# Low-rank products of decay and of a in three single-pass parts instead of whole float32 products

## The edit

The two token-side tiles (96 x 256 each) become one tile `tl2`, and once, at the start of the stage, ScalarE writes its high part `tlh` and VectorE its low part `tll`. The two weight tiles of a unit become one tile `wa2`; in every unit ScalarE writes its high part `wah` behind its first fill, and VectorE its low part `wal` behind its own first fill. Each product is then three fp32r products of 256 columns. TensorE's wait for the weights' transfer moves to ScalarE.

```diff
+        low_rank = sem("low_rank")
...
-        tlw = mb("tlw", [LORA_W, T])
-        tla = mb("tla", [LORA_A, T])
+        tl2 = mb("tl2", [LORA_W, 2, T])
+        tlw, tla = tl2[:, 0, :], tl2[:, 1, :]
...
-        w2s = mb("w2s", [LORA_W, P])
-        a2s = mb("a2s", [LORA_A, P])
+        wa2 = mb("wa2", [LORA_W, 2, P])
...
+            tlh, tll = tb("tlh", [LORA_W, 2, T], F32R), tb("tll", [LORA_W, 2, T], F32R)
+            wah, wal = tb("wah", [LORA_W, 2, P], F32R), tb("wal", [LORA_W, 2, P], F32R)
...
                 fill(1)
-                pe.wait_ge(lora_in, 32 * u + 32)
                 after(V, "sk")
-                mm(ps[:, 0, 0:T], w2s[:], tlw[:])
-                E.step("lora", mm(ps[:, 0, T:2 * T], a2s[:], tla[:]))
+                for i in range(2):
+                    o = ps[:, 0, i * T:(i + 1) * T]
+                    mm(o, wah[:, i, :], tlh[:, i, :], True, False)
+                    mm(o, wah[:, i, :], tll[:, i, :], False, False)
+                    last = mm(o, wal[:, i, :], tlh[:, i, :], False, True)
+                E.step("lora", last)
                 chunk(3, 0)
...
                 fill(1)
+                act.wait_ge(lora_in, 32 * u + 32)
+                fn("wh", wah[:], wa2[:])
 
                 after(E, "tr1")
...
                 fill(1)
+                after(A, "wh")
+                tt("wl", wal[:], wa2[:], wah[:].bitcast(F32), ALU.subtract)
                 after(A, "cv")
                 shift(2, "v", 1, 0)
...
             def _(act):
+                nc.scalar.activation(tlh[:], tl2[:], ACT.Copy).then_inc(low_rank, 1)
                 mix_act(act, 0, False, True)
...
             def _(dve):
+                dve.wait_ge(low_rank, 1)
+                nc.vector.tensor_tensor(tll[:], tl2[:], tlh[:].bitcast(F32), ALU.subtract)
                 mix_dve(dve, 0, False, True)
```

More of the change, by code:

```diff
@@ L609, in load_lora @@
         def load_lora(eng, u):
-            eng.dma_start(w2s[:], a["rwkv_w2"][0][:, bass.ds(u * P, P)]).then_inc(lora_in, 16)
-            eng.dma_start(a2s[:], a["rwkv_a2"][0][:, bass.ds(u * P, P)]).then_inc(lora_in, 16)
+            eng.dma_start(wa2[:, 0, :], a["rwkv_w2"][0][:, bass.ds(u * P, P)]).then_inc(lora_in, 16)
+            eng.dma_start(wa2[:, 1, :], a["rwkv_a2"][0][:, bass.ds(u * P, P)]).then_inc(lora_in, 16)
         def load_gate(eng, u):
@@ L816, in _ @@
                     act.wait_ge(D_.sem, D_.after("shift3"))
-                    A.step("tlw", nc.scalar.activation(tlw[:], lf[0:LORA_W, 0, :], ACT.Tanh))
-                    A.step("tla", nc.scalar.activation(tla[:], lf[0:LORA_A, 1, :], ACT.Copy))
+                    A.step("tlw", nc.scalar.activation(tlw, lf[0:LORA_W, 0, :], ACT.Tanh))
+                    A.step("tla", nc.scalar.activation(tla, lf[0:LORA_A, 1, :], ACT.Copy))
                     split_hi(act, 0, 6)
@@ L1024, in build @@
                         + [f"{x}{i}" for i in LV for x in "YX"])
-            act_names = ["uv", "cv", "ur", "uk", "cq", "ck", "tw", "ta", "sqk", "tq", "wex", "winv", "winc",
+            act_names = ["wh", "uv", "cv", "ur", "uk", "cq", "ck", "tw", "ta", "sqk", "tq", "wex", "winv", "winc",
                          "sqq", "egr", "ege", "edt", "ah0", "ah1", "bt", "kd0", "kd1", "v", "sv00", "sv01", "sv10", "sv11",
                          "vb0", "vb1", "gates", "yw", "xd0", "xd1", "xd2", "xd3", "xf0", "xf1"]
-            dve_names = (["sv"] + [f"c{j}v" for j in range(3)] + ["sr", "sk", "kx"]
+            dve_names = (["wl", "sv"] + [f"c{j}v" for j in range(3)] + ["sr", "sk", "kx"]
                          + [f"c{j}{x}" for j in range(3) for x in "qk"]
```

## The program it belongs to

```python
p_rwkv = p_rwkv + (token_shift(p_rwkv) - p_rwkv) * rwkv_mix
r, k, v, lw, la, lg = _split(p_rwkv, RWKV_SPLITS)
w_log = -softplus(-(rwkv_w0 + tanh(lw) @ rwkv_w2)) - 0.5      # (256 x 96) @ (96 x 2048)
decay = exp(-exp(w_log))
a = sigmoid(rwkv_a0 + la @ rwkv_a2)                            # (256 x 96) @ (96 x 2048)
...
x = x + rmsnorm((sigmoid(gA) * y_A + sigmoid(gB) * y_B) @ w_out)
x = x + rmsnorm(SwiGLU(rmsnorm(x)))
```

## Where the time went without the edit

| | before |
|---|---|
| median of 3 runs | 2117.68 us (2117.16 to 2118.33) |
| the profiled execution: time, span | 2115.33 us, 2113.6 us |
| TensorE matmul busy | 98% of the span |
| VectorE busy, ScalarE busy | 67%, 52% |
| mean granted TensorE clock | 0.997 |
| one high split on ScalarE, 128x768 (L286) | 833 ns mean |
| one low split on VectorE, 128x768 (L291) | 967 ns mean |
| chain that ended last | PE 92%, DVE 2%, issue 1%, ACT 1% |

### Profiler output for the unedited kernel

How to read it: one execution, slowest core, us unless ns; L and a number is a source line. 1 busy time by engine, 2 the same in 40 slices (tenths; PEclk the granted TensorE clock), 3 DMA queues, 4 the chain that set the end, 5 groups by cost and what they waited for, 6 DMA issues and landing times.

```text
span 2113.6 us, 49505 instructions
## 1 busy us (share of the span) xinstructions
PE 2079.8 (98%) x20584; PEld 1798.8 (85%) x20584; DVE 1423.1 (67%) x2864; ACT 1095.8 (52%) x2075; POOL 160.7 (8%) x277
## 2 busy tenths in 40 slices
PE   8999999999999999999999999999999999999998
PEld 7988888889889888888988888888888888878886
DVE  6768777877877877787787784755445445454446
ACT  6655655655555565565555554554444444444444
POOL 3001011011101101101100110000000000000000
PEclk9999999999999999999999999999999999999999
DMA  9744544445444455544554434655555555544553
GB/s 248 179 124 129 148 130 127 125 125 155 126 125 128 124 142 134 133 126 125 145 133 127 116 105 133 219 193 185 190 187 190 187 182 178 196 172 186 198 186 132
DMA packets 387534, 327.31 MB, mean 155 GB/s; under 512 B 11808, under 2 KB 334352, under 8 KB 381200
## 3 DMA queue, kind: packets, MB, share of 16 engines
q1 hardware_dynamic: 375552, 319.16, 51.3%
q10 hardware_dynamic: 11792, 5.42, 1.0%
HBM read 322.45 MB, written 2.10 MB: 154 GB/s over the span
## 4 chain that ended last, share of the span: by engine, by line
PE 92%; DVE 2%; issue 1%; ACT 1%; DVEq 0%; ACTq 0%
PE ps L296 15%; PE ps L1067 13%; PE ps L298 12%; PE ps L297 12%; PE ps L594 11%; PE ps L598 11%; PE ps L596 11%; PE ps L419 1%; PE ps L421 1%; PE ps L420 1%; PE ps L1165 1%; PE ps L2239 0%; PE ps L1235 0%; PE ps L1206 0%; DVE early L1532 0%
## 5 line engine op out<-in xcount | busy, mean ns | idle before, releaser
L296 PE MATMUL ps<-hi_all,xh 128*128 128x384 f32 (+1 forms) x1568 | 561.2, 358 | 4.0 <-DVE lo_all L291 4.0
L586 DVE TENSOR_TENSOR lo_all<-stage,hi_all 128x1024 fp32r<-128x1024 f32 x263 | 322.0, 1225 | 349.1 <-ACT hi_all L582 348.7
L298 PE MATMUL ps<-hi_all,xl 128*128 128x384 f32 (+1 forms) x1568 | 528.8, 337 | 0.0
L297 PE MATMUL ps<-lo_all,xh 128*128 128x384 f32 (+1 forms) x1568 | 527.2, 336 | 0.0
L582 ACT ACTIVATE hi_all<-stage 128x1024 fp32r<-128x1024 f32 x260 | 275.4, 1060 | 398.0 <-PE ps L598 398.0
L291 DVE TENSOR_TENSOR lo_all<-stage,hi_all 128x768 fp32r<-128x768 f32 (+1 forms) x400 | 378.6, 967 | 106.3 <-ACT hi_all L286 103.1
L286 ACT ACTIVATE hi_all<-stage 128x768 fp32r<-128x768 f32 (+1 forms) x400 | 324.6, 833 | 182.3 <-PE ps L298 174.4
L296 PEld LDWEIGHTS ps<-hi_all,xh 128*128 128x128 f32 x1568 | 294.2, 188 | 36.1 <-issue 24.4
L297 PEld LDWEIGHTS ps<-lo_all,xh 128*128 128x128 f32 x1568 | 295.1, 188 | 0.7
L298 PEld LDWEIGHTS ps<-hi_all,xl 128*128 128x128 f32 x1568 | 294.6, 188 | 1.0
L594 PE MATMUL ps<-hi_all,xh 128*128 128x512 f32 x704 | 276.4, 393 | 1.8 <-DVE xl L541 1.8
(11 more groups left out here) (291 smaller groups left out, 2676.7 us busy)
## 6 DMA issues: line engine op xcount, KB each, us to landing
stage<-in_w_in SPq DMA_DIRECT2D x288, 512.0 KB, 5.6
stage<-in_ffn_w_gate SPq DMA_DIRECT2D x44, 1024.0 KB, 5.2
stage<-in_ffn_w_up SPq DMA_DIRECT2D x44, 1024.0 KB, 5.1
stage<-in_ffn_w_down SPq DMA_DIRECT2D x22, 2048.0 KB, 7.6
stage<-in_w_out SPq DMA_DIRECT2D x16, 344.0 KB, 4.3
stage<-in_w_out SPq DMA_DIRECT2D x8, 516.0 KB, 4.6
stage<-in_w_in SPq DMA_DIRECT2D x8, 448.0 KB, 5.9
stage<-in_w_out SPq DMA_DIRECT2D x8, 336.0 KB, 4.4
```

The costliest lines, as they stand in the source:

```text
L296: nc.tensor.matmul(o, xh[:, kc, xs], high, start=kc == 0, stop=False)
L297: nc.tensor.matmul(o, xh[:, kc, xs], low, start=False, stop=False)
L298: return nc.tensor.matmul(o, xl[:, kc, xs], high, start=False, stop=kc == KC - 1)
L586: nc.vector.tensor_tensor(wlo[b], src, whi[b].bitcast(F32), ALU.subtract).then_inc(ffn_lo, 1)
```

## On the chip

New time over old: 0.9979, so close to no change.

| | before | after |
|---|---|---|
| median, 12 runs each | 2117.41 us (2115.17 to 2118.33) | 2113.32 us (2110.88 to 2114.91) |
| ratio | | 0.9979, 95% interval 0.9970 to 0.9988 |
| profiled execution: time, span | 2115.33, 2113.6 us | 2113.21, 2111.5 us |
| mean granted TensorE clock | 0.997 | 0.998 |

The changed kernel is 4.1 us faster.

What follows compares the result with a forecast made beforehand. It took TensorE as nearly always busy, but VectorE's chain to the low split as binding the next quantum. Of 1.8 us saved perhaps 0.5 stays, against 0.5 us lost once: near zero, 2117.4 us, range 2114.6 to 2120.4.

Steps and rivals of the forecast that it cites:

- strongest way to faster: Whole kernel: all of TensorE's saving kept and a shorter pass, 2114.5 us, hardly over the bound; faster given 0.07.
- 0.5 us kept: Units' mixing stage: of TensorE's 1.8 us saving in 16 units most is lost to waiting, perhaps 0.5 us kept.
- 0.5 us lost: Stage start and first unit: tokens' splits and a subtraction with no chunk steps to hide it may cost 0.5 us once.
- The wait that was to swallow the gain: Next quantum at 909.29: VectorE's gapless chain from 905.17 releases it, so TensorE coming 0.1 us earlier waits.
- The size of the saving: Two low-rank products on TensorE: about 0.1 us saved per unit, 1.8 us in 16 units.
- A pass of the split product: Low-rank products: 0.18 us at 384 columns, less 0.053 us for 128 columns fewer, estimated at 0.12 us.
- The block before: Two low-rank products before the change: four passes from 907.29, over at 908.22, 0.93 us per unit.
- 0.82 us for the block after: Two low-rank products after the change: six passes of 0.12 us and 0.1 us of starting.
- the 0.1 us of starting: Low-rank products after the change: 0.1 us added to six passes, making 0.82 us.
- The splits in units 1 to 15 are free: From the second unit: ScalarE's copy, about 0.5 us, and VectorE's subtraction, under 0.68 us, fall into idle time, delaying nothing.
- The first unit's cost: Tokens' splits, about 0.6 and 0.7 us, and the first unit's unhidden subtraction may cost 0.5 us once.

## Afterwards

### Why the prediction was wrong

The change was predicted at 2117.4 us, no change, within 2114.6 to 2120.4; measured 2113.32 us, 4.1 us faster (ratio 0.9979, interval 0.9970 to 0.9988). The main cause: in a unit, the stretch on TensorE from its first low-rank product to the next chunk product (the block) takes 0.2 us less, 0.83 us for 1.03, and nothing takes that back. With both kernels traced again on one chip a unit took 75.934 us before and 75.720 after, 3.0 us over 14 units. With the whole products put back and all splits left, the kernel took 2115.98 us, 2.7 us more than the changed one. The prediction had named this outcome, all of TensorE's saving kept, as its strongest way to faster, 2114.5 us, and gave it little chance because of the wait in point 1. Its own terms, 0.5 us kept and 0.5 us lost, cancel and give the time of before, 2117.7 us, and not 2117.4.

1. **The wait that was to swallow the gain does not exist.** The prediction took VectorE's run of work from 905.17 to 909.18 us, and the next quantum's start at 909.29 with that low split as its releaser, for a chain that binds. After the change the quantum starts at 909.19 while the split runs from 908.34 to 909.29. VectorE's list runs ahead of TensorE's (`FIRST + LEAD` against `FIRST`), so the split that ends beside this quantum's start is not its input, which VectorE had finished some 6.7 us earlier; the 0.17 us of idle time ahead of the quantum stood there in both traces, once put down to the split, once to "issue", for which the profile shows no wait. With two of the three passes of each split product taken out, the block lost 0.48 us more, the unit 0.58 us, and the kernel took 2107.56 us. This step decided the forecast.

2. **The size of the saving was 0.2 us and not 0.1 us per unit.** A pass of the split product was sized rightly, 0.12 us. The block before was taken to the end of its last pass, 0.93 us; to the start of the next product it was 1.04 us, and the same distance after is 0.84. The prediction's 0.82 us for the block after already held the 0.1 us of starting, so the two ends did not match. Part was left out altogether: the wait for the weights' transfer moves off TensorE, and put back alone it cost 0.06 us per unit (block 0.89 us for 0.83, unit 75.775 us for 75.717). So some 0.15 us come from three short passes in place of a whole float32 product, and 0.06 us from the wait. The records show where: a whole product is two recorded matmuls whose starts lie 0.216 us apart, 0.43 us, and a split one three that lie 0.118 us apart, 0.35 us. The Trainium skill, FP8 and Floating Point Precision, section TensorE Precision Notes, gives a true float32 product as four passes through the array and the reduced form as a read truncated to a shorter type. By that rule a product goes from four passes to three; the trace agrees with the direction, 0.49 us for each whole product (0.98 for two, without the wait) and 0.42 us for each split one (0.83 for two).

3. **The splits in units 1 to 15 are free, as predicted.** ScalarE's takes 0.40 us and VectorE's 0.42 us, in idle times of 1.0 and 2.0 us before the change. With these two splits narrowed to 2 of 128 columns, the kernel took 2113.10 us, a unit 75.716 us for 75.717.

4. **The first unit's cost was about right.** The prediction put 0.5 us on the tokens' splits and on a first unit without idle time for the weights' ones; from its transposes to those of the next unit it took 66.22 us before and 66.91 after, 66.38 and 66.92 in the second pair of traces, and 66.78 us with the whole products put back and the splits kept. The first unit has no chunk steps for VectorE to idle in, and the tokens' subtraction stands ahead of it: 0.69 us, as this row of the changed kernel's timeline shows, and later TensorE waits 0.70 us where before it did not:
```profile
77.40 0.69 DVE L1932 TENSOR_TENSOR tll<-tl,tlh 96x512 fp32r<-96x512 f32 x1 [2.81 <-ACT tlh L1922]
...
92.87 0.21 PE L1069 MATMUL ps<-headsel,early 128*32 128x2 f32 x5 [0.70 <-ACT early L1393]
```

5. **The last unit's bursts were not in the sum.** Its bursts of 48 tiny products show TensorE pausing inside them before, and only ahead of them after. Timeline of TensorE, before:
```profile
1265.35 0.55 PE L1067 MATMUL ps<-xi,late 32*32 32x16 f32 x43
1266.70 0.24 PE L1067 MATMUL ps<-xi,late 32*32 32x16 f32 x5 [0.80 <-issue]
1268.96 0.59 PE L1067 MATMUL ps<-yc,xs 32*32 32x16 f32 x48
1271.57 0.59 PE L1067 MATMUL ps<-xi,late 32*32 32x16 f32 x48
1272.58 0.17 PE L1067 MATMUL ps<-yc,xs 32*32 32x16 f32 x1 [0.42 <-issue]
1273.27 0.58 PE L1067 MATMUL ps<-yc,xs 32*32 32x16 f32 x47 [0.53 <-issue]
```
and after:
```profile
1263.82 0.59 PE L1069 MATMUL ps<-xi,late 32*32 32x16 f32 x48
1267.02 0.58 PE L1069 MATMUL ps<-yc,xs 32*32 32x16 f32 x48 [0.52 <-issue]
1269.62 0.59 PE L1069 MATMUL ps<-xi,late 32*32 32x16 f32 x48
1270.63 0.58 PE L1069 MATMUL ps<-yc,xs 32*32 32x16 f32 x48 [0.42 <-issue]
```
From the first of these rows to the last it is 7.92 us before and 6.81 after, 1.1 us. Both traces of the kernel before split the same two bursts, after the 43rd and after the 1st product; neither trace of the changed kernel does, nor do those with the wait put back or the splits narrowed. With the whole products put back and the splits kept, one burst is split again, at another place:
```profile
1271.80 0.25 PE L1069 MATMUL ps<-yc,xs 32*32 32x16 f32 x9 [0.42 <-issue]
1272.69 0.51 PE L1069 MATMUL ps<-yc,xs 32*32 32x16 f32 x39 [0.65 <-issue]
```
With one pass in place of three it is split after the 41st product. So the pauses go with TensorE's list of instructions and not with the splits. In these four traces (two of before, one each of the other two kernels) the later pause stands behind the same number of recorded TensorE instructions, 33,730 from the start, though that is another product of the burst in each kernel. The changed kernel passes that number inside a burst too and does not pause. What sets these pauses stays open; no run tested it alone.

The sum: 3.0 us in 14 units, 0.2 us in the last unit's own block and 1.1 us in its bursts, less about 0.6 us in the first, 3.7 us of the 4.1; the interval of the ratio spans 2.5 to 6.4 us. The two first profiles showed only 2.1 us between them, because two things that vary from one execution to the next fell differently in them. That execution of the kernel before had fast starts in the quanta that follow bursts of tiny products between the inverse's levels, 28 ns at each of six places in a unit, 2.3 us in 14 units. It also had a drop of the granted clock in the last unit, about 1.5 us, where the changed kernel's had none.

### What to carry to other kernels

When TensorE is busy throughout, take a releaser in a bracket as binding only after checking in the code which buffer the waiting instruction needs: with splits running ahead, two engines' pieces end side by side without one holding the other. Measure a block from its first start to the start of what follows it, and count waits that move off the busy engine. Before a difference of 0.1% is read from two traces, look at where each profiled execution lies among the times of its kernel.

### What the runs showed of the hardware that was not expected

- A satisfied wait ahead of a product cost TensorE 0.06 us in units 1 to 15 (block 0.89 us with it and 0.83 without for the split products, 1.03 and 0.98 for the whole ones). In the first unit, where no chunk product stands behind, it cost nothing: 0.71 us to the next quantum for the split products and 0.68 for the whole ones, with and without it.
- Behind the first product of a quantum after tiny ones, the next come either every 174 ns or 177, 185, 176 and 182 ns apart. One execution of a kernel shows the first kind in all six places of its units, another of the same kernel the second kind in all but one of 84, and one kernel's execution both. What sets it stays open.
- The granted clock dropped to 1.2 GHz for 3.4 us at the start of the last unit's output products in some executions and not in others of the same kernel. The windows of before (columns: stretch, its length, busy time and count of each engine, then the granted clock, DMA share and GB/s):
```profile
1225.00:1230.00 5.00, 4.13 (x98) 3.77 (x98) 4.41 (x19) 4.36 (x11) 0.00 (x0) 0.78 0.07 22
1230.00:1235.00 5.00, 5.00 (x47) 4.05 (x46) 3.36 (x9) 2.13 (x8) 0.00 (x0) 0.88 0.00 0
```
and of the changed kernel's first trace:
```profile
1225.00:1230.00 5.00, 4.15 (x111) 3.50 (x113) 4.41 (x19) 4.37 (x11) 0.00 (x0) 1.00 0.05 13
1230.00:1235.00 5.00, 4.41 (x43) 3.64 (x44) 4.76 (x14) 2.85 (x10) 0.24 (x1) 1.00 0.04 9
```
A stretch at 1.2 GHz inside them spaces the products of 344 columns 0.29 us apart, at 2.4 GHz 0.16 us, and costs 1.5 us. In the first window TensorE was busy about 4.1 of the 5 us in both, so its load there does not tell the two apart. In the changed kernel's second trace the same two windows stand at 0.85 and 0.81; the second trace of the kernel before has its drop at 1274.5 us instead. The spread among executions of the changed kernel is 4.0 us, as much as the whole effect, and the clock goes with it: the fastest execution, 2110.88 us, has a mean granted clock of 0.999, the slowest, 2114.91 us, one of 0.997.
